# Layer B of a two-layer streaming trunk: the prompt's and the running streams' attention moved into one unrolled block

## What was changed

`prompt_attention` and `decode_attention` go, and `fused_fox` takes their place: one block, unrolled, in which each of 32 slots holds a big and a small query tile of one pair of heads and one step (in the first four slots two steps) of the running streams. The probabilities and their turned copies have one buffer for each of the two tiles, and everything that is turned passes through four PSUM banks in rotation. Keys and queries are turned as natural rows, once for both heads of a pair, and GpSimd copies the halves. The streams' keys are multiplied two tiles at a time, and their outputs are stored straight from the diagonal blocks. The log forget values are cumulated by VectorE inside the projection, with TensorE turning them there. The residual rows are written to DRAM at the end of the first MLP and read back in the last phase, because `core.h` now serves as buffers of the attention.

```diff
             fb = sb("f_bias", [P, 16])
             z, e, u, t, m = (sb(f"f_{x}", [P, RT, 16]) for x in "zeutm")
             facc = ps("f_acc", [P, RT, 16])
+            cache_T, prompt_T = ps("cache_T", [P, 2, HALF]), ps("prompt_T", [P, 2, HALF])
+            room = core.h[:].rearrange("p r d -> p (r d)")
+            lf = room[:, 0:D].rearrange("p (t c) -> p t c", c=P)
+            c, zero = room[0:16, D:2 * D], room[:, 2 * D:3 * D]
+            ca = room[:, 5 * D:5 * D + NKEY]
+            at = 5 * D + NKEY
+            ch = room[:, at:at + 2 * NKEY].rearrange("p (x k) -> p x k", x=2)
+            at += 2 * NKEY
+            lbd, cn, total = room[:, at:at + P], room[:, at + P:at + P + NQ], room[:, at + P + NQ:at + P + NQ + 1]
+            cp = room[0:16, 3 * D:5 * D].rearrange("p (x k) -> p x k", x=2)
+            s_lf, s_ct, s_cv, s_cd = sem("lf"), sem("ct"), sem("cv"), sem("cd")
+            core.s_nat_b = [[sem(f"{x}_rows{i}") for i in range(2)] for x in "kq"]
             s_fl, s_fs, s_fw, s_fm, s_fv, s_fa, s_fo = (sem(x) for x in ("fl", "fs", "fw", "fm", "fv", "fa", "fo"))
         block = ctx.enter_context(nc.Block())
...
+            def forget_turned(r):
+                if r == 1:
+                    pe.wait_ge(s_lf, 16 * NB)
+                    for t in range(CT):
+                        ins = pe.transpose(cache_T[:, t // 4, t % 4 * P:(t % 4 + 1) * P], lf[:, t, :], core.ident)
+                    ins.then_inc(s_ct, 1)
+                if r == 3:
+                    pe.wait_ge(s_cv, 2)
+                    pe.matmul(facc[:, 0, :], lbd, core.const[:, C_FRAME:C_FRAME + NQ], start=True, stop=True).then_inc(s_ct, 1)
+                    for t in range(RT - 1):
+                        ins = pe.transpose(prompt_T[0:16, t // 4, t % 4 * P:(t % 4 + 1) * P], z[:, t, :], core.ident)
+                    ins.then_inc(s_ct, 1)
 
             if first:
...
@@ -328,6 +372,41 @@
                 dve.tensor_scalar(z[:], z[:], 0.0, None, ALU.min).then_inc(s_fv, 1)
                 dve.wait_ge(s_fv, 13)
                 dve.tensor_tensor(z[:], z[:], t[:], ALU.subtract).then_inc(s_fv, 1)
+                dve.memset(zero, 0.0).then_inc(s_cv, 1)
+                dve.wait_ge(s_fv, 14)
+                dve.tensor_tensor(lbd.rearrange("p (b h) -> p b h", h=16), z[:, RT - 1:RT, :].to_broadcast([P, NB, 16]),
+                                  core.const[:, C_STREAM:C_STREAM + NB].unsqueeze(2).to_broadcast([P, NB, 16]),
+                                  ALU.mult).then_inc(s_cv, 1)
+            def cache_cumulated():
+                dve.wait_ge(s_ct, 2)
+                for x in range(2):
+                    dve.wait_ge(s_cv, 2 + x)
+                    dve.tensor_tensor_scan(ca[:, x * HALF:(x + 1) * HALF], cache_T[:, x, :], zero[:, 0:HALF],
+                                           ca[:, HALF - 1:HALF] if x else 0.0, ALU.add, ALU.add).then_inc(s_cv, 1)
+                dve.tensor_tensor_scan(cn, facc[:, 0, :], zero[:, 0:NQ], 0.0, ALU.add, ALU.add).then_inc(s_cv, 1)
+                dve.wait_ge(s_cv, 5)
+                dve.tensor_copy(total, ca[:, PAST - 1:PAST]).then_inc(s_cv, 1)
+                dve.wait_ge(s_cv, 6)
+                dve.tensor_scalar(ca[:, 0:PAST], ca[:, 0:PAST], total, -1.0, ALU.subtract, ALU.mult).then_inc(s_cv, 1)
+                dve.scalar_tensor_tensor(ca[:, PAST:NKEY].rearrange("p (b q) -> p b q", q=NQ),
+                                         cn.unsqueeze(1).to_broadcast([P, NB, NQ]), -1.0,
+                                         core.const[:, C_STREAM:C_STREAM + NB].unsqueeze(2).to_broadcast([P, NB, NQ]),
+                                         ALU.mult, ALU.mult).then_inc(s_cv, 1)
+                dve.wait_ge(s_cv, 8)
+                dve.tensor_copy(ch[:, 0, :].bitcast(F32R), ca).then_inc(s_cv, 1)
+                dve.wait_ge(s_cv, 9)
+                dve.tensor_tensor(ch[:, 1, :].bitcast(F32R), ca, ch[:, 0, :], ALU.subtract).then_inc(s_cv, 1)
+            def prompt_cumulated():
+                dve.wait_ge(s_ct, 3)
+                dve.tensor_copy(c, prompt_T[0:16].rearrange("p a b -> p (a b)")).then_inc(s_cv, 1)
+                dve.wait_ge(s_cv, 11)
+                dve.tensor_tensor_scan(c, c, zero[0:16, :], 0.0, ALU.add, ALU.add).then_inc(s_cv, 1)
+                dve.wait_ge(s_cv, 12)
+                dve.tensor_copy(cp[:, 0, :].bitcast(F32R), c).then_inc(s_cv, 1)
+                dve.wait_ge(s_cv, 13)
+                dve.tensor_tensor(cp[:, 1, :].bitcast(F32R), c, cp[:, 0, :], ALU.subtract).then_inc(s_cv, 1)
 
             def gained(r):
...
+                    if forget and i == 2 and r == 4:
+                        cache_cumulated()
+                    if forget and i == 2 and r == 6:
+                        prompt_cumulated()
...
-                if rows_in:
-                    load_h(r - 1)
-            if rows_in:
-                load_h(RT - 1)
+                load_h(r - 1)
+            load_h(RT - 1)
...
-                for k in range(2):
-                    sp.wait_ge(s_y[k], 16 * ((RT - k + 1) // 2))
+            else:
+                for r in range(RT):
+                    sp.wait_ge(s_de, (STEPS - 1) * ND + 2 * r + 5)
+                    sp.dma_start(rows_out(r), h[:, r, :]).then_inc(s_y[r % 2], 16)
+            for k in range(2):
+                sp.wait_ge(s_y[k], 16 * ((RT - k + 1) // 2))
...
+def fused_fox(nc, core, tag, q_rows, k_rows, v_rows, k_new, v_new, k_cache, v_cache, cum, cum_parts, o_rows):
...
+        use = fox_uses()
+        nat = [[core.h[:, 2 * x + i, :].rearrange("p (t e) -> p t e", e=P) for i in range(2)] for x in range(2)]
+        new, vn = core.h[:, 4:6, :], core.h[:, 6, :]
+        vr = core.h[:, 7:9, :].rearrange("p x (t e) -> p x t e", e=P)
+        khi, klo = sb("kT_hi", [P, 2, 2, SEQ], F32R), sb("kT_lo", [P, 2, 2, SEQ], F32R)
+        q2, q2b = (sb(x, [P, 2, 2, SEQ], F32R) for x in ("qT", "qT_aux"))
+        pr = [sb("probs_big", [P, 2, SEQ]), sb("probs_small", [P, 2, HALF])]
+        wT = [sb("wT_big", [P, 2, SEQ]), sb("wT_small", [P, 2, HALF])]
+        oT = sb("o_T", [P, KINDS, P])
+        ost = sb("o_rows", [P, 4, P])
+        nmx, dsum, rinv = (sb(x, [P, 4, KINDS, 2]) for x in ("neg_max", "row_sum", "inv_sum"))
+        ident_r, mask_r = sb("ident_r", [P, P], F32R), sb("mask_r", [P, P], F32R)
...
+        S = [ps("s_big", [P, 2, HALF]), ps("s_small", [P, 1, HALF])]
+        OB = ps("ob", [P, 2, P])
+        bank = [ps(f"turn{i}", [P, 4, P]) for i in range(TR_BANKS)]
+        s_fill, s_free = ([sem(f"{x}{i}") for i in range(TR_BANKS)] for x in ("filled", "emptied"))
+        s_s, s_nm, s_e = ([sem(f"{x}{i}") for i in range(KINDS)] for x in ("s", "nm", "exp"))
...
+            def dup(p, j):
+                keys, cols = kq_parts(j)
+                i, c = use["kq", p, j]
+                pool.wait_ge(s_qb, 1 if p == 0 else (3, 3, 5, 5)[j] if p == 1 else 2 * p + 3)
+                for m in range(2):
+                    if p or j or m:
+                        pool.wait_ge(s_dup, 8 * p + 2 * j + m)
+                    else:
+                        pool.wait_ge(s_c, 2)
+                    pool.wait_ge(s_kh, 2 * (4 * p + j) + m + 1)
+                    rows, other = slice(64 * m, 64 * m + 64), slice(64 - 64 * m, 128 - 64 * m)
+                    if keys:
+                        pool.tensor_copy(khi[other, p % 2, m, cols], khi[rows, p % 2, m, cols].bitcast(F32)).then_inc(s_dup, 1)
+                    else:
+                        pool.tensor_copy(q2b[0:64, p % 2, m, cols], q2[rows, p % 2, m, cols].bitcast(F32)).then_inc(s_dup, 1)
...
+            def take(key):
+                i, n = use[key]
+                if n:
+                    pe.wait_ge(s_free[i], n)
+                return bank[i], s_fill[i]
+            def kq_unit(p, j):
+                x, t0 = j // 2, 4 * (j % 2)
+                if j % 2 == 0:
+                    pe.wait_ge(s_nat[x][p % 2], 16 * (p // 2 + 1))
+                out, filled = take(("kq", p, j))
+                for t in range(4):
+                    ins = pe.transpose(out[:, t, :], nat[x][p % 2][:, t0 + t, :], core.ident)
+                ins.then_inc(filled, 1)
...
+            def scores(n, kind, m):
+                t, p, par = tile_of(n, kind), n // 4, n // 4 % 2
+                if n % 4 == 0 and kind == 0 and m == 0:
+                    for j in range(4):
+                        i, c = use["kq", p, j]
+                        pe.wait_ge(s_free[i], c + 1)
+                    pe.wait_ge(s_dup, 8 * (p + 1))
+                    pe.wait_ge(s_ax[par], 32 * (p // 2 + 1))
+                if 2 * n + m:
+                    pe.wait_ge(s_e[kind], 2 * n + m)
+                keys = (t + 1) * P
+                for k0 in range(0, keys, HALF):
+                    w = min(HALF, keys - k0)
+                    out = S[kind][:, k0 // HALF, 0:w]
+                    q = q2[:, par, m, t * P:(t + 1) * P]
+                    pe.matmul(out, q, khi[:, par, m, k0:k0 + w], start=True, stop=False)
```

(163 more changed lines are left out.)

1201 lines of the change are left out of this document (486 added, 715 removed).

## What the kernel has to compute

```python
def fox_attend(q, cq, q_pos, k, v, ck, k_pos):
    s = jnp.einsum('bqhd,bkhd->bhqk', q, k, preferred_element_type=jnp.float32)
    s = s * (B_HEAD_DIM ** -0.5)
    bias = jnp.transpose(cq, (0, 2, 1))[..., :, None] - jnp.transpose(ck, (0, 2, 1))[..., None, :]
    mask = k_pos[None, :] <= q_pos[:, None]
    p = jax.nn.softmax(jnp.where(mask, s + bias, NEG), axis=-1)
    return jnp.einsum('bhqk,bkhd->bqhd', p.astype(v.dtype), v)
...
    # layer B, with D_MODEL 1024, 16 heads of 64, D_FF 4096
    bk, bv, fl = jnp.split(rmsnorm(h, norm_kv) @ w_kvf, [B_QK, 2 * B_QK], axis=-1)
    blogf = jax.nn.log_sigmoid(fl + b_f)
    c_all = jnp.cumsum(f_all, axis=1)      # cached and new log forget values
    qb = hn @ w_q_b[j]
    mix = o.reshape(b, t, B_QK) @ w_o_b[j]
    h = h + mix
    h = h + sq_relu_mlp(rmsnorm(h, norm_mlp[l]), w_up[l], w_down[l])
```

## Baseline

| What | us |
|---|---|
| Median of 3 runs (lowest, highest) | 3642.13 (3638.36, 3660.02) |
| Profiled execution: its own time | 3651.96 |
| Profiled execution: span | 3650.3 |
| TensorE (PE) busy | 3386.5 (93%) |
| VectorE (DVE) busy | 1669.8 (46%) |
| ScalarE (ACT) busy | 1091.0 (30%) |
| GpSimd (POOL) busy | 564.5 (15%) |

### One profiled run, no edit

How to read it: one execution, slowest core, us unless ns; L and a number is a source line. 1 busy time by engine, 2 the same in 40 slices (tenths; PEclk the granted TensorE clock), 3 DMA queues, 4 the chain that set the end, 5 groups by cost and what they waited for, 6 DMA issues and landing times. The chain is left out here.

```text
span 3650.3 us, 56709 instructions
## 1 busy us (share of the span) xinstructions
PE 3386.5 (93%) x22218; PEld 2931.3 (80%) x22218; DVE 1669.8 (46%) x2754; ACT 1091.0 (30%) x2082; POOL 564.5 (15%) x340
## 2 busy tenths in 40 slices
PE   8998999789999999996999788859969999999998
PEld 6887888668999999995888677746658899999997
DVE  5423788654444444444121466624423444444445
ACT  3002777533211112213010266623322211122212
POOL 2121122221112112111111000000011122122121
PEclk9999999989999999998999899969989999999999
DMA  4234777340111111101222433257751111111111
GB/s 154 95 108 145 236 234 238 113 168 29 41 46 46 34 46 46 34 23 50 69 79 75 91 77 82 53 137 278 269 190 64 35 46 37 43 46 36 45 52 52
DMA packets 239751, 341.61 MB, mean 94 GB/s; under 512 B 92432, under 2 KB 158512, under 8 KB 239600
## 3 DMA queue, kind: packets, MB, share of 16 engines
q1 hardware_dynamic: 217968, 300.84, 26.1%
q10 hardware_dynamic: 17424, 29.97, 2.2%
q0 software_dynamic: 4224, 8.92, 0.8%
HBM read 295.69 MB, written 43.98 MB: 93 GB/s over the span
## 5 line engine op out<-in xcount | busy, mean ns | idle before, releaser
L901 DVE SCALAR_TENSOR_TENSOR h_rows<-m_dn,m_factor,h_rows 128x512 f32<-128x512 f32 x576 | 429.0, 751 | 311.7 <-PE m_dn L146 311.7
L144 PE MATMUL m_dn<-m_wa,m_wb 128*128 128x512 f32 x1152 | 449.3, 390 | 0.4
L146 PE MATMUL m_dn<-m_wa,m_wb 128*128 128x512 f32 x1152 | 449.0, 390 | 0.0
L145 PE MATMUL m_dn<-m_wa,m_wb 128*128 128x512 f32 x1152 | 448.7, 390 | 0.0
L885 DVE TENSOR_TENSOR m_rows<-m_rows 128x384 f32<-128x384 f32 x192 | 165.6, 862 | 455.9 <-ACT m_rows L774 455.9
L144 PE MATMUL m_up<-b_xt_hi,m_wa 128*128 128x384 f32 x768 | 259.4, 338 | 7.4 <-DVE m_wb L891 4.5
L144 PE MATMUL m_up<-c_xt_hi,m_wa 128*128 128x384 f32 x768 | 257.8, 336 | 7.4 <-DVE m_wb L891 4.5
L628 POOL TENSOR_TENSOR m_wa<-m_up_raw,m_wa 128x2048 fp32r<-128x2048 f32 x32 | 148.1, 4628 | 744.6 <-ACT m_wa L764 744.6
L145 PE MATMUL m_up<-b_xt_lo,m_wa 128*128 128x384 f32 x768 | 258.7, 337 | 0.0
L146 PE MATMUL m_up<-b_xt_hi,m_wa 128*128 128x384 f32 x768 | 258.7, 337 | 0.0
L146 PE MATMUL m_up<-c_xt_hi,m_wa 128*128 128x384 f32 x768 | 257.3, 335 | 0.0
(11 more groups left out here) (321 smaller groups left out, 6838.4 us busy)
## 6 DMA issues: line engine op xcount, KB each, us to landing
fa_k_tiles<-in_cache_a_k SPq DMA_DIRECT2D x64, 512.0 KB, 3.8
fa_v_tiles<-in_cache_a_v SPq DMA_DIRECT2D x64, 512.0 KB, 5.5
m_up_raw<-in_w_up SPq DMA_DIRECT2D x32, 1024.0 KB, 5.5
m_dn_raw<-in_w_down SPq DMA_DIRECT2D x32, 1024.0 KB, 4.9
db_k_tiles<-in_cache_b_k SPq DMA_DIRECT2D x64, 512.0 KB, 4.7
db_v_tiles<-in_cache_b_v SPq DMA_DIRECT2D x64, 512.0 KB, 4.2
qkv_w_raw<-in_w_qkv_a SPq DMA_DIRECT2D x24, 512.0 KB, 3.8
m_rows<-o_scratch SPq DMA_DIRECT2D x18, 512.0 KB, 3.7
```

The source lines that it names most:

```text
L144: pe.matmul(out, lh, rh, start=start, stop=False)
L145: pe.matmul(out, lh, rl, start=False, stop=False)
L146: return pe.matmul(out, ll, rh, start=False, stop=stop)
L901: dve.scalar_tensor_tensor(hc, dns[n % 3], r2[:, r:r + 1], hc, ALU.mult, ALU.add).then_inc(s_de, 1)
```

## Expected

TensorE was taken to bound the kernel. Layer B's attention was to fall from 656 to 529 us, a gain of 127 us, less about 3 us for cumulation and 5 us for residual rows: net 118, so 3525 us, range 3490 to 3572.

## On the chip

| What | Before | After |
|---|---|---|
| Median, us (runs) | 3646.63 (4) | 3464.96 (4) |
| Lowest and highest, us | 3638.36, 3660.02 | 3463.81, 3467.68 |
| Profiled execution: its own time, us | 3651.96 | 3463.89 |
| Span, us | 3650.3 | 3462.1 |

The account below looks back on a forecast made before the run.

Parts of the forecast that it names:

- filling: Layer B's attention: one chain's waits are filled with the other's work; of 656 us about 116 us were idle.
- 33 us of idle time: New attention block of layer B: 496 us of TensorE work at 97% busy, plus some 18 us of start and end, 529 us.
- TensorE's work, 540 - 14 - 15 - 15 = 496 us: Layer B's attention: TensorE's work shrinks through single turning, no selection and no cold ends, to 496 us.
- the second turning of the prompt's keys and queries: Layer B's attention: a pair's keys and queries are turned once instead of twice, saving about 14 us of issue.
- the selection of the streams' outputs: Layer B's attention: the 15.0 us of selection, with its 6.9 us of waits, goes.
- the cold ends: Starts and ends of layer B's two attention blocks, with the granted clock climbing again: 15 us less TensorE work.
- VectorE and ScalarE do not bind: Layer B's new block: about 215 + 110 and 209 + 90 us of work, some 60% of the block, so neither binds.
- The strongest way to slower: New block: single-buffered probabilities and four shared banks stall TensorE to 75% busy; block 680 us, kernel 3675; slower by over 1%: 0.03.
- The cumulation in the projection: Projection: the cumulation costs TensorE seventeen small products, about 3 us.
- Reading the residual rows back: Start of the last phase: reading the rows back costs perhaps 5 us, their store almost nothing.

## Looking back

### Why the prediction was right in direction and too small in size

The forecast was 3525 us with a range from 3490 to 3572; the kernel took 3464.96 us against 3646.63, 182 us less.

**The main cause, filling, was foreseen.** Two walks that each left TensorE waiting now share one order of work. Layer B's attention took 656 us in two blocks and takes 454 in one: TensorE is idle 28 us of the new block, against 116 before, and busy 426 us, against 540. The forecast had 33 us of idle time. Of the 114 us less busy time an estimated 22 us is the granted clock, as products ran 63 us at its lower level before and 11 us now, and the forecast had put 15 us on that. So filling gave about 110 of the block's 202 us and less work about 92. With the streams' steps taken out of the slots and run behind them, the kernel took 3577.6 us, 113 us more, and TensorE's idle time rose again to 106 us. That run bounds filling from above, since those steps also lose their own running ahead; it agrees with the share that the traces give.

**The step that failed is TensorE's work, 540 - 14 - 15 - 15 = 496 us:** its busy time in the two blocks less the second turning of the prompt's keys and queries, the selection of the streams' outputs and the cold ends. It fell by 114.4 us instead of 44. The largest term was missing altogether: the sum had none for the streams' scores and biases, though the change said that their keys are multiplied two tiles at a time. Charged from the start of each product to the next one's, they shrank from 97.1 to 53.8 us, with as many columns as before. Four score products run side by side in 32 columns of the array each, the bias needs its whole width, and in the kernel before a turn from one kind to the other left 200 to 250 ns. That kernel had 18 groups of each kind per stream; the change multiplies two key tiles at a time with both biases ahead, so 5, and products of 32 columns begin after wider ones 43 times instead of 177. Three runs showed it. With the old order alone put back, on the same products, the kernel took 3480.5 us, 16 us more: that is 0.26 us for each of 61 more turns and ways back. With single tiles alone it took 3478.2 us, 13 us more, of which at that price some 5 us go with the doubled number of products; with both 3501.7 us, 36.7 us more. The other 6 of the 43 us were not put back. "Changing tiling mode (not just tile) drains the TensorE" is how the Trainium skill has it, in "TensorEngine Tiling (Array Packing)", section "Tiling Modes"; the trace agrees, with those 200 to 250 ns.

**Smaller sizes of the same step.** Turning the prompt's keys and queries once instead of twice saved 24.6 us, not 14: the sum had only halved the number of products, and each of them also costs less, 115 ns by its start against 153 before; why was not tested. The selection was worth 16.6 us, close to the 15 of the sum. Turning the streams' keys fell by 8.2 us and the cumulation left the block with 4.1 us; both had been left out. These terms are read from the two traces alone, and no run put them back one by one.

**VectorE and ScalarE do not bind, as forecast.** They are busy 60% and 71% of the block's middle. The strongest way to slower that was named, TensorE stalled by single-buffered probabilities and four shared banks until it is only 75% busy, did not come: TensorE is busy 375.59 of 380 us there.

**The price behind the block was too low.** The cumulation in the projection was about right: the projection grew by 1.6 us, against 3. Reading the residual rows back had been given 5 us. From the attention's last product to the first of the output product the way grew by 17.6 us. TensorE has no wait for the residual rows there: its wait for the attention's output grew by 13.9 us, from 7.5 to 21.4, and its waits for the output product's weights and for the second half of the turned rows by 2.0 and 1.7 us. GpSimd's DRAIN at the block's end took 10.5 us, and the first load of the next phase comes behind the barrier that follows it. With the last eight stores moved from GpSimd's queue to SyncE's the DRAIN still took 9.9 us and the kernel 3461.5 us, a difference that its runs do not separate from the new kernel's. No run removed the DRAIN, so its share of the 17.6 us is argued from the trace.

### What to carry to other kernels

When products are regrouped, count the turns between narrow and full-width weights, and not only columns: two key tiles at a time and both biases ahead of the scores were worth 37 us here without any change in the arithmetic. Where two independent chains each leave the bounding engine waiting, put one's steps into the other's slots; the idle time that this can give back is read from the two blocks' busy rows, ends included, and was forecast to 5 us. Before a row's busy time is taken as work, compare it with the starts of its products.

### What the runs showed of the hardware

- In the kernel before, a turn from 32-column weights to full-width weights held up the next weight load for 201 ns, and the way back took 250 ns; records of the same kind followed each other in 5 to 130 ns there. Where only the order of the products was changed, 61 more turns and ways back cost 16 us, 0.26 us each.
- A score product over 256 columns costs nearly twice one over 128: 59 ns by its start against 35. With twice as many products of half the columns each, the score products of the cached keys went from 30.5 to 35.6 us, so for them the columns count for more than the number.
- GpSimd's DRAIN at the end of a block took 82 to 90 ns for each DMA that it had issued there: 0.72 us for 8, 7.9 for 96, 9.9 for 120, 10.5 for 128. In blocks where GpSimd issued none it took up to 4.6 us. Whether all stores on another queue would end it was not tried.
